# Reordering gate products, late weight splits and conditioning loads in a two-layer float32 hybrid transformer

**Trace summary.** One profiled execution on the slowest core, in us unless ns is written; L12 is line 12 of the kernel. 1 busy time (PEld: TensorE's weight loads), 2 busy tenths in 40 slices (PEclk: granted clock), 3 DMA queues, 4 the chain that ended last, 5 costly groups with the idle time before them and its releaser, 6 DMA issues.

```text
span 1305.4 us, 13525 instructions
## 1 busy us (share of the span) xinstructions
PE 1192.3 (91%) x5163; PEld 891.6 (68%) x5163; DVE 869.4 (67%) x1579; ACT 467.9 (36%) x833; POOL 25.9 (2%) x30
## 2 busy tenths in 40 slices
PE   3889999589989988999987999995998998999998
PEld 2668888456556566888866888872575655788887
DVE  6877776646676677777467687854476776755553
ACT  2434443101154544444344344411112453634441
POOL 7000000000000000000000000000000000000000
PEclk9989999887969998999998999997977899999999
DMA  9898896155511018877348888833653010576641
GB/s 357 287 332 307 313 335 238 45 171 142 185 35 65 33 51 304 297 281 275 126 165 289 311 321 312 311 129 125 150 177 125 33 33 33 194 237 215 216 155 65
DMA packets 153461, 253.70 MB, mean 194 GB/s; under 512 B 9639, under 2 KB 128053, under 8 KB 145205
## 3 DMA queue, kind: packets, MB, share of 16 engines
q1 hardware_dynamic: 152692, 251.53, 56.1%
q10 hardware_dynamic: 704, 1.30, 0.3%
HBM read 251.76 MB, written 1.05 MB: 194 GB/s over the span
## 4 chain that ended last, share of the span: by engine, by line
PE 79%; DVE 10%; DMA 6%; SPq 2%; issue 1%; ACT 1%; DVEq 0%; ACTq 0%
PE ps L581 10%; PE ps L583 10%; PE ps L582 10%; PE ps L686 10%; PE ps L602 7%; PE ps L604 7%; PE ps L606 7%; DMA tall<-in_ffn_w_out_dram 4%; PE ps L564 4%; PE ps L796 2%; PE ps L731 2%; PE ps L593 2%; PE ps L706 1%; PE ps L705 1%; DVE h L1348 1%
## 5 line engine op out<-in xcount | busy, mean ns | idle before, releaser
L581 PE MATMUL ps<-wh,uh 128*128 128x512 f32 x640 | 252.6, 395 | 0.0
L583 PE MATMUL ps<-wlo,uh 128*128 128x512 f32 x640 | 249.5, 390 | 0.0
L582 PE MATMUL ps<-wh,ul 128*128 128x512 f32 x640 | 249.2, 389 | 0.0
L1325 DVE TENSOR_TENSOR wlo<-wide,wh 128x1024 fp32r<-128x1024 f32 x176 | 204.9, 1220 | 6.7 <-ACT wh L953 6.7
L953 ACT CAST wh<-wide 128x1024 fp32r<-128x1024 f32 x176 | 173.2, 1050 | 23.5 <-DMA wide<-in_ffn_w_in_dram 23.5
L686 PE MATMUL ps<-wide,u 128*128 128x512 f32 (+2 forms) x320 | 130.0, 567 | 28.7 <-issue 28.7
L602 PE MATMUL ps<-th,fh 128*128 128x512 f32 x352 | 144.3, 410 | 5.7 <-DVE fl L1360 5.7
L1354 DVE TENSOR_TENSOR tlo<-tall,th 128x1024 fp32r<-128x1024 f32 x104 | 123.3, 1221 | 27.2 <-ACT th L960 26.5
L604 PE MATMUL ps<-th,fl 128*128 128x512 f32 x352 | 141.3, 401 | 0.0
L606 PE MATMUL ps<-tlo,fh 128*128 128x512 f32 x352 | 141.0, 401 | 0.0
L583 PEld LDWEIGHTS ps<-wlo,uh 128*128 128x128 f32 x640 | 120.1, 188 | 25.6
(11 more groups left out here) (255 smaller groups left out, 1371.0 us busy)
## 6 DMA issues: line engine op xcount, KB each, us to landing
wide<-in_ffn_w_in_dram SPq DMA_DIRECT2D x176, 512.0 KB, 5.1
ada<-in_ada_w_dram SPq DMA_DIRECT2D x60, 1024.0 KB, 7.7
tall<-in_ffn_w_out_dram SPq DMA_DIRECT2D x44, 1024.0 KB, 6.4
wide<-in_w_in_dram SPq DMA_DIRECT2D x14, 1024.0 KB, 7.7
tall<-in_w_out_dram SPq DMA_DIRECT2D x8, 1024.0 KB, 7.3
ada<-in_ada_w_dram SPq DMA_DIRECT2D x16, 512.0 KB, 6.0
wide<-in_c_cmp_w_dram SPq DMA_DIRECT2D x4, 1024.0 KB, 10.4
wide<-in_w_in_dram SPq DMA_DIRECT2D x4, 832.0 KB, 8.0
```

What stands on the lines that cost most here:

```text
L581: mm(o, uh[:, k, rows_], wh[:, hsl, :, k, :], start=(k == 0), stop=False, skip_group_check=True)
L582: mm(o, ul[:, k, rows_], wh[:, hsl, :, k, :], start=False, stop=False, skip_group_check=True)
L583: i = mm(o, uh[:, k, rows_], wlo[:, s, :, k, :], start=False, stop=(k == KD - 1), skip_group_check=True)
L1325: tt(wlo[:, n % 2, :, ks, :], raw, wh[:, (n + 1) % 2, :, ks, :].bitcast(F32), ALU.subtract)\
```

**Timings so far.**

| what | value |
|---|---|
| median of 3 runs | 1303.82 us (1299.4 to 1305.32) |
| profiled execution, own time | 1307.19 us |
| its span in the profile | 1305.4 us |
| PE busy | 1192.3 us, 91% |
| PEld busy | 891.6 us, 68% |
| DVE busy | 869.4 us, 67% |
| ACT busy | 467.9 us, 36% |
| chain that ended last | PE 79%, DVE 10%, DMA 6% |
| from 100 to 200 us (first feed-forward) | PE busy 100.00 us, granted clock 1.00, 16 DMA engines busy 0.89, 320 GB/s |

**Reference program.**

```python
cond = jax.nn.silu(c)
for l in range(2):
    mod = (cond @ ada_w[l] + ada_b[l]).reshape(1, 9, 1, 1024)      # ada_w[l]: 1024 x 9216
    sh1, sc1, g1, sh2, sc2, g2, sh3, sc3, g3 = [mod[:, i] for i in range(9)]
    u = rms_norm(h, norm_g[l, 0]) * (1.0 + sc1) + sh1
    h = h + 0.5 * g1 * swiglu(u, ffn_w_in[l, 0], ffn_w_out[l, 0])  # 1024 -> 2 x 2816 -> 1024
    u = rms_norm(h, norm_g[l, 1]) * (1.0 + sc2) + sh2
    h = h + g2 * hybrid_mixer(u, ...)                              # projections, attention, w_out
    u = rms_norm(h, norm_g[l, 2]) * (1.0 + sc3) + sh3
    h = h + 0.5 * g3 * swiglu(u, ffn_w_in[l, 1], ffn_w_out[l, 1])

def swiglu(u, w_in, w_out):
    gate, up = jnp.split(u @ w_in, 2, axis=-1)
    return (jax.nn.silu(gate) * up) @ w_out
```

**Patch.** In each feed-forward block, ACT and DVE handle two of the next block's four `wide` slices, then Silu or the product, then the other two slices and the `tall` rows. The last conditioning round moves behind the split of the last `fa`. SP loads pieces 22 and 23 behind the mixer's first and second weights, and DVE sums four pieces (20 to 23) in the mixer instead of three. PE waits for the last conditioning round before the mixer's gate rows.

```diff
-F0_PIECES = [..., (12, 13), (14, 15, 16), (17, 18), (19, 20), (21, 22, 23)]
+F0_PIECES = [..., (12, 13), (14, 15), (16, 17), (18, 19), (20, 21)]
@@ SP, ffn
-                    if f == 0:
-                        for n in F0_PIECES[b][2:]:
-                            ada_f0(l, n)
@@ SP, layer
                 n = WIDE_M
                 fill_wide(l, n, [cols(n, 0, 512, 720, 416), cols(n, 208, 720, 928, 416)], ...)
+                ada_f0(l, 3 * KD - 2)
                 n += 1
                 fill_wide(l, n, [cols(n, 0, 1440, 1696, 320), cols(n, 256, 2208, 2272, 320)], ...)
+                ada_f0(l, 3 * KD - 1)
@@ PE, mixer
+                pe.wait_ge(mod_red, rounds_at(l, 0, ROUNDS[0] - 1))
                 for hf in range(2):
                     gate_row(3 * DM + hf * 512, 2 + hf)
@@ ACT, ffn
                     if b + 1 < NB:
-                        for c in range(4):
+                        for c in range(2):
                             round_wide(l, f, b + 1, c)
-                    if b:
-                        for a in range(2):
-                            round_tall(l, 2 * f, 2 * b + a)
                     act.wait_ge(gu_ready, gu_at(l, f, b, 1))
                     for t in range(NT):
                         A(fs[:, t, :], ps[:, gu_bank(b, t), 0:SEQ], ACT.Silu).then_inc(silu_ready, 1)
-                    if b == 0:
-                        for a in range(2):
-                            round_tall(l, 2 * f, a)
+                    if b + 1 < NB:
+                        for c in range(2, 4):
+                            round_wide(l, f, b + 1, c)
+                    for a in range(2):
+                        round_tall(l, 2 * f, 2 * b + a)
@@ DVE, ffn
                     if b + 1 < NB:
-                        for c in range(4 if b else 2):
+                        for c in range(2):
                             rest_wide(l, f, b + 1, c)
                     if b:
                         for n in pieces[b - 1][1:]:
                             ada_step(l, f, n)
-                        for a in range(2):
-                            rest_tall(l, j, 2 * b + a)
                     for t in range(NT):
                         dve.wait_ge(silu_ready, ff_at(l, f, b, t, 2))
                         tt(fa[:, t, :], fs[:, t, :], ps[:, gu_bank(b, t), SEQ:2 * SEQ], ALU.mult).then_inc(fa_s, 1)
-                    if b == 0:
+                    if b + 1 < NB:
                         for c in range(2, 4):
                             rest_wide(l, f, b + 1, c)
-                        for a in range(2):
-                            rest_tall(l, j, a)
+                    for a in range(2):
+                        rest_tall(l, j, 2 * b + a)
                     for r in ROUND_AT.get(b, ()):
-                        if r < rounds:
+                        if r < min(rounds, 5):
                             mod_round(l, f, r)
...
                 rest_f(l, f, NB - 1)
+                if rounds == 6:
+                    mod_round(l, f, 5)
@@ DVE, mixer
-                for n in F0_PIECES[NB - 1]:
+                for n in range(F0_PIECES[NB - 1][0], 3 * KD):
                     ada_step(l, 0, n)
```

More of the change, by code:

```diff
@@ L92 @@
 ADA_L = ADA_F0 + ADA_F1
-F0_PIECES = [(0, 1), (2, 3), (4, 5), (6, 7), (8, 9), (10, 11), (12, 13), (14, 15, 16), (17, 18), (19, 20), (21, 22, 23)]
+F0_PIECES = [(0, 1), (2, 3), (4, 5), (6, 7), (8, 9), (10, 11), (12, 13), (14, 15), (16, 17), (18, 19), (20, 21)]
 ROUNDS = (6, 6)
```

**Forecast.** TensorE was taken to set the time, never idling in steady blocks, so only its waits could give anything. The terms 22 + 14 + 5 = 41 us took 1304 to 1263 us, range 1248 to 1285 us.

**Outcome.** Run time went down by 3.3%.

The changed kernel takes 1259.99 us (median of three runs, 1258.26 to 1260.76) against 1303.82 us before: 43.8 us less, ratio 0.967 with a 95% interval of 0.963 to 0.971.

The account below looks back on a forecast made before the run.

Parts of the forecast that it names:

- The mixer's start: Start of each mixer: weights ahead of pieces 22 and 23 let the first projection begin sooner; 22 of 28.7 us kept.
- The wait for the product: Feed-forward turn waiting for product `fa`, four places: Silu and product ahead remove the wait; 14 of 21.3 us kept.
- a wait for split weights: Feed-forward blocks with nearly saturated transfers: part of the 21.3 us product wait returns in this form, leaving 14 us gained.
- The last split behind the last round: Last `fa` split, three places, 5.7 us: moving the last conditioning round behind it gains 5 us.
- The strongest way to a loss, late splits in each of 44 blocks: Splits after Silu 1.2 us late per block: 53 us lost against 41 won, 1316 us; thought unlikely, slower: 0.04.
- The added wait of TensorE for the last conditioning round: Before the mixer's gate rows: costs nothing, since that round is done before the last down product ends.

**Why the prediction was right, and which of its steps was not.**

The prediction was 1263 us, from three waits of TensorE that it expected to shrink; measured were 1259.99 us. The main cause of the outcome is the first of them: the mixer's first weights no longer stand behind conditioning pieces that can only be loaded once the mixer has begun to sum. That loading order alone took the kernel before from 1302.84 to 1278.55 us, and putting only the queue order back into the changed kernel cost 24.9 us. That the total came within about 3 us is partly luck: measured one by one, the three terms were 2.3 us too small, 3.4 us too large and 1.2 us too small, and these misses nearly cancel.

- **The mixer's start, 22 us expected of 28.7 us: 24.3 us measured.** The expected mechanism held, with its price: the first weights, issued ahead of the last two conditioning pieces, are there when the input is. The second weights queue behind a piece that VectorE must make room for, and TensorE waits 2.6 and 2.5 us for them; VectorE's extra sum delayed its latent work in the first mixer, where TensorE waits 1.1 us for it. What the sum left out is the clock: before, TensorE idled 14.35 us ahead of the first projection, and the first half of that projection then took 8.4 us at a mean granted clock of 0.69, while the second half, of as many matmuls, took 5.6 us at 1.00 right after it. The second mixer shows the same (8.4 us at 0.68, then 5.6 us at 1.00). The changed kernel runs both halves at 1.00 in 11.3 us. The windows view shows it, of the kernel before and then of the changed one (stretch, its length, busy us and instructions of PE, PEld, DVE, ACT and POOL, granted clock, DMA share, GB/s):

```profile
265.60:274.00 8.40, 8.40 (x17) 4.45 (x18) 0.00 (x0) 0.00 (x0) 0.00 (x0) 0.69 0.42 113
274.00:279.60 5.60, 5.60 (x18) 3.05 (x17) 0.00 (x0) 0.51 (x1) 0.00 (x0) 1.00 0.01 3
```

```profile
242.60:253.90 11.30, 11.30 (x34) 5.91 (x32) 8.54 (x8) 1.85 (x4) 0.00 (x0) 1.00 0.49 172
```

- **The wait for the product, 14 us expected of 21.3 us: 10.6 us measured with this part alone. This is the step that failed.** The prediction had the wait go and part of it return as a wait for split weights, because the transfers are nearly saturated. No such wait came: it is 0.8 us before and after. The wait for the product itself fell by 15.6 us, as late `tall` rows no longer hold Silu, and 5.7 us of it stayed, behind conditioning pieces that land late and that VectorE sums ahead of the product. What came back is VectorE's own order: the splits put behind the product stand ahead of the conditioning rounds, and TensorE waits 3.1 us for the rounds' sums and 2.5 us for their gate rows. Moving the product ahead of the `tall` rows alone gave 16.3 us. Moving it ahead of two wide slices too, with the rounds ahead of these late splits as well, gave 20.7 us and no wait for the rounds. So the late `tall` rows were the larger part of the gain, and the splits ahead of the rounds took part of it back.
- **The last split behind the last round, 5 us expected: 6.2 us measured alone.** The step was that the split no longer waits for the round; all three waits of 1.89 us went. At the end of the feed-forward that ends layer one, 1.5 us came back, as the turn of the normed input waits 3.64 us there instead of 2.15 us: VectorE's splits, residual and norm set the end.
- **The strongest way to a loss, late splits in each of 44 blocks:** not seen. The waits for split weights stayed at 0.8 us in all, and these lie in the mixers.
- **The added wait of TensorE for the last conditioning round, put at nothing:** no run shows a row for it. In the first layer of the changed kernel that round's sum ends at 230.7 us, and the last matmul of the down product starts at 235.1 us.

The three parts alone sum to 24.3 + 10.6 + 6.2 = 41.1 us, and together they gave 43.8 us. The 2.7 us between lie within the interval of the result, so the parts are nearly independent, each at its own place on TensorE's path.

**What to carry to other kernels.**

In a queue that issues in program order, look for a transfer whose own buffer is free but which stands behind one that must wait for its buffer: here that order alone cost 24 us in two places. In an engine's program, put first what TensorE is about to wait for, and then look at what the moved work now stands ahead of: the product moved ahead of late rows gained 15.6 us of waiting and lost 5.6 us of it to a short reduction that came behind the same rows. With the reduction left behind them, moving the late `tall` rows alone gained more than moving the wide slices too (16.3 against 10.6 us); with the reduction put first, both moved gained 20.7 us. Neither the `tall` rows alone nor the changed kernel was run with the reduction put first, and the changed kernel still shows these 5.6 us of waits.

**What the runs showed of the hardware.**

A long wait of TensorE cost time twice here. After the 5.85 us wait in the second block of the kernel before, the next 4.8 us ran at a granted clock of 0.50, the 1.2 GHz level; after the 1.62 us wait at the same place of the changed kernel the clock stayed at 1.00, the 2.4 GHz level, and 4.8 us held 23 matmuls instead of 14. The length of one wait alone does not tell: in the first mixer of the changed kernel, a wait of 2.61 us was followed by 1.00, and two waits of 0.79 and 1.11 us, which began within 3 us of each other, by 0.50 from 268.7 to 271.9 us. From the windows view, of the kernel before and then of the changed one:

```profile
67.90:73.60 5.70, 0.00 (x0) 0.00 (x0) 4.26 (x6) 2.55 (x4) 0.00 (x0) 0.94 1.07 386
73.70:78.50 4.80, 4.80 (x14) 3.90 (x15) 3.48 (x4) 2.75 (x4) 0.00 (x0) 0.50 1.07 376
```

```profile
69.60:74.40 4.80, 4.80 (x23) 3.94 (x24) 4.68 (x5) 2.88 (x4) 0.00 (x0) 1.00 1.07 387
```

The Trainium skill, "TensorE: Matmul & The Clock Gate", section "What's actually happening", says that the throttled clock is the engine's default and that activity releases it. The trace agrees: the stretch behind the wait of 5.85 us shows 0.50, and 100 to 200 us of the kernel before, where TensorE never idles, show 1.00. The busy time of TensorE's three down-product lines, which follow the waits for the product and for the last split, fell from 144.3, 141.3 and 141.0 us to 140.6, 137.7 and 137.9 us, 10.4 us in all with the same count of matmuls, while the gate and up lines stayed at 252.6, 249.2 and 249.5 us. So part of what the removed waits gave stands in no row of waits.
